# Token sums moved to GpSimd, first weight mix of a sevenfold product made earlier, and its parts combined and scaled straight after it

## The edit

- The four sums over token blocks are made by GpSimd; VectorE goes from the product straight to the split of z.
- The mix for the first pair of each sevenfold job stands on VectorE ahead of the low part of the unit four before the job, in place of one before it.
- VectorE (in super 0 ScalarE) empties the three parts that lie in the job banks behind the unit that ends each of them, ahead of the next low part, in place of 8 and 6 units before the job's end.
- In the last super all parts are combined and the four pieces squared and scaled after the low parts of all units of the last two wide jobs; before, half of it stood ahead of the last four of those low parts and the rest between the steps of the tail. The (0, 0) piece now takes the place of the outer sum, whose tile was exchanged with it.
- The gain row mlp_post is requested after 4 in place of 6 of the last eight units of w_down.

```diff
-                        mix_ahead_of[n - (len(PAIR_ORDER) if n > job.at else 1)] = r
+                        mix_ahead_of[n - len(PAIR_ORDER)] = r
...
-        outer_sum = wide_rows[:, 1, PIECES[1]]
+        outer_sum = wide_rows[:, 0, PIECES[0]]
...
-        def parts_emptied_with(job, n):
-            inner, outer = job.last - 3, job.last - 2
-            return {job.last - SPLIT_SLOTS: ((2, inner),), job.last - SPLIT_SLOTS + 2: ((0, outer), (1, outer))}.get(n, ())
+        def parts_ended_by(job, n):
+            return {(INNER, 2 * job.pairs - 2): (2,), (OUTER, 2 * job.pairs - 2): (0, 1)}.get(job.kinds[n - job.at], ())
...
-            loads(seven[-1].last + 6)
+            loads(seven[-1].last + 4)
...  (scalar: take_seven)
+                    for part in parts_ended_by(job, n) if s == 0 else ():
+                        bank, dst = sums_of_seven(job)[part]
+                        e.wait_ge(*unit_used.at(n))
+                        e.activation(dst, banks[:, bank, :], ACT.Copy).then_inc(*kept.inc((job.id, part)))
                     freed(n)
...
                     e.wait_ge(*inv_square_made.at(1))
+                    for half, c in ((1, 1), (0, 1), (1, 0), (0, 0)):
+                        e.wait_ge(*combined.at((half, c)))
+                        square_down(c, half)
...
-            square_combined(0, 1)
-            square_combined(0, 0)
             take_down(s, 2, 0)
             take_down(s, 3, 0)
-            square_combined(1, 1)
-            square_combined(1, 0)
...  (vector: take_up)
-                sums_over_tokens(s, c, v)
+                e.wait_ge(*product.at(("z", s, c)))
                 split(("z", s, c), "b", slice(k, k + 2), BOTH, v)
...
-            def combine_upper(job):
+            def combine_seven(job):
+                c22 = wide_rows[:, 1, PIECES[1]]
                 e.wait_ge(*unit_used.at(job.last))
                 e.wait_ge(*taken.at((job.id, 2)))
                 e.tensor_tensor(inner_sum, inner_sum, aux[:, 0, :], ALU.add).then_inc(*combined.inc("first"))
                 e.wait_ge(*combined.at("first"))
                 e.wait_ge(*taken.at((job.id, 1)))
                 e.tensor_tensor(cross_sum, cross_sum, inner_sum, ALU.add).then_inc(*combined.inc("second"))
+                e.tensor_tensor(inner_sum, inner_sum, outer_sum, ALU.add).then_inc(*combined.inc("third"))
                 e.wait_ge(*combined.at("second"))
-                e.tensor_tensor(inner_sum, inner_sum, outer_sum, ALU.add).then_inc(*combined.inc("third"))
+                e.tensor_tensor(c22, cross_sum, outer_sum, ALU.add).then_inc(*combined.inc((1, 1)))
                 e.wait_ge(*combined.at("third"))
                 e.tensor_tensor(inner_sum, inner_sum, aux[:, 2, :], ALU.add).then_inc(*combined.inc((0, 1)))
+                e.tensor_tensor(cross_sum, cross_sum, aux[:, 3, :], ALU.subtract).then_inc(*combined.inc((1, 0)))
                 e.wait_ge(*kept.at("second product"))
-                e.tensor_tensor(upper_left, aux[:, 0, :], value[:, 0, :], ALU.add).then_inc(*combined.inc((0, 0)))
-
-            def combine_lower():
-                e.tensor_tensor(outer_sum, cross_sum, outer_sum, ALU.add).then_inc(*combined.inc((1, 1)))
                 e.wait_ge(*combined.at((1, 1)))
-                e.tensor_tensor(cross_sum, cross_sum, aux[:, 3, :], ALU.subtract).then_inc(*combined.inc((1, 0)))
+                e.tensor_tensor(outer_sum, aux[:, 0, :], value[:, 0, :], ALU.add).then_inc(*combined.inc((0, 0)))
...  (vector: take_seven)
+                    for part in parts_ended_by(job, n) if s else ():
+                        bank, dst = sums_of_seven(job)[part]
+                        e.wait_ge(*unit_used.at(n))
+                        signal_before, event = seven[s - 1].freed[part]
+                        e.wait_ge(*signal_before.at(event))
+                        e.tensor_tensor(dst, dst, banks[:, bank, :], ALU.add).then_inc(*taken.inc((job.id, part)))
                     freed(n)
                     if n == job.at + 3:
                         split_sums(s, len(up[s]) - 1)
...
-                    if s == SUPERS - 1 and n == job.last - 4:
-                        combine_upper(job)
+                if s == SUPERS - 1:
+                    combine_seven(job)
+                    for half, c in ((1, 1), (0, 1), (1, 0), (0, 0)):
+                        scale_down(s, c, half)
...  (vector: after the last super)
-            add_down(s, 2, 0)
-            for c in range(3):
-                scale_down(s, c, 0)
-            add_down(s, 3, 0)
-            combine_lower()
-            scale_down(s, 3, 0)
+            take_down(s, 2, 0)
+            take_down(s, 3, 0)
             e.wait_ge(*product.at(("down", 0, 3)))
-            add_normed("pool", 0, ("down", 0, 3), lambda: scale_down(s, 0, 1))
+            add_normed("pool", 0, ("down", 0, 3), lambda: None)
             lows(after)
             mean_squares("pool", 0, ("pool", 0, 3))
             add_down(s, 2, 1)
             scale_rows("pool", 0, 1, "norm_a")
-            scale_down(s, 1, 1)
             scale_down(s, 2, 1)
...  (gpsimd)
+            def sums_over_tokens(s, c, z):
+                x11, x21, x12, x22 = (z[:, f, half * P:(half + 1) * P] for f in range(2) for half in BOTH)
+                s1, s2, s3, s4 = (token_sums[:, i, :] for i in range(4))
+                e.wait_ge(*product.at(("z", s, c)))
+                if s or c:
+                    e.wait_ge(*x_low.at(("z_sums", s, c - 1) if c else ("z_sums", s - 1, len(up[s]) - 1)))
+                e.tensor_tensor(s1, x21, x22, ALU.add).then_inc(*sums_made.inc(("first", s, c)))
+                e.tensor_tensor(s3, x11, x21, ALU.subtract).then_inc(*sums_made.inc(("third", s, c)))
+                e.wait_ge(*sums_made.at(("first", s, c)))
+                e.tensor_tensor(s2, s1, x11, ALU.subtract).then_inc(*sums_made.inc(("second", s, c)))
+                e.wait_ge(*sums_made.at(("second", s, c)))
+                e.tensor_tensor(s4, x12, s2, ALU.subtract).then_inc(*sums_made.inc((s, c)))
```

More of the change, by code:

```diff
@@ L1224, in take_seven @@
                         split_sums(s, len(up[s]) - 1)
[L1225 to L1228, removed]
                 if s == SUPERS - 1:
@@ L1233, in take_seven @@
                     e.wait_ge(*inv_square_made.at(1))
-            def square_combined(half, c):
-                e.wait_ge(*combined.at((half, c)))
-                square_down(c, half)
+                    for half, c in ((1, 1), (0, 1), (1, 0), (0, 0)):
+                        e.wait_ge(*combined.at((half, c)))
+                        square_down(c, half)
             highs(after + 6)
@@ L1800, in vector @@
             turned_piece("up", 1, 3)
[L1802 to L1813, removed]
             def split_sums(s, c):
@@ L1851, in take_down @@
                 scale_down(s, c, half)
-            def combine_upper(job):
-                upper_left = wide_rows[:, 0, PIECES[0]]
+            def combine_seven(job):
+                c22 = wide_rows[:, 1, PIECES[1]]
                 e.wait_ge(*unit_used.at(job.last))
@@ L2222, in gpsimd @@
                                         ALU.mult).then_inc(*row_gained.inc(("up", half, c)))
+                if (name, half) == (("up", "post"), 1):
+                    for s in range(SUPERS):
+                        for c, job in enumerate(up[s]):
+                            sums_over_tokens(s, c, value_of(job))
         for program in (sync, tensor, scalar, vector, gpsimd):
```

## The computation

```python
m = rms_norm(h, mlp_pre_gain[l])
z = jnp.square(jax.nn.relu(jnp.einsum("bsd,df->bsf", m, w_up[l])))   # 256 x 8192
z = jnp.einsum("bsf,fd->bsd", z, w_down[l])                          # 256 x 2048
h = h + rms_norm(z, mlp_post_gain[l])
...
# second block, first layer
hdn = rmsnorm(x, norm_a[i])
proj = hdn @ w_in_a[i]
```

## Where the time went without the edit

| what | us |
|---|---|
| median of 3 runs (lowest to highest) | 2020.92 (2020.07 to 2021.38) |
| time of the profiled execution / its span | 2020.92 / 2019.1 |
| PE busy in the span | 1986.5 |
| DVE busy in the span | 1580.7 |
| ACT busy in the span | 1076.9 |
| POOL busy in the span | 16.8 |
| DVE busy in 500 to 580 us (80 us), PE busy there | 67.38, 80.00 |
| the four token sums, one each (L1808, L1809, L1811, L1813) | 0.29, 0.28, 0.28, 0.29 |
| PE busy in 388 to 392 and 392 to 396 us | 2.49, 0.00 |
| PE busy in 1010 to 1020 and 1020 to 1030 us | 7.46, 7.00 |

### Profiler output for the unedited kernel

The page is one execution under the profiler, slowest core; times in us unless marked ns, Lnnn a source line. Parts: engine busy times, 40 slices in busy tenths (PEclk is TensorE's granted clock), DMA queues, the critical chain, the costliest instruction groups (busy, mean ns, idle before and its releaser), DMA issues.

```text
span 2019.1 us, 28522 instructions
## 1 busy us (share of the span) xinstructions
PE 1986.5 (98%) x11269; PEld 1739.1 (86%) x11269; DVE 1580.7 (78%) x2080; ACT 1076.9 (53%) x1485; POOL 16.8 (1%) x23
## 2 busy tenths in 40 slices
PE   7999999899999999999989999999999999999998
PEld 7999988788888888888868898888888888888887
DVE  6999976979798797978987766566577888888764
ACT  6767564655454554645555455455443545454543
POOL 0000002000000000000000000000000000000000
PEclk9999999999999999999989999999999999999999
DMA  8655563575765747557457565657566444555572
GB/s 296 188 178 168 182 236 125 175 251 165 221 217 158 241 136 249 191 171 242 126 173 234 190 207 178 202 174 239 188 193 185 153 158 159 165 161 173 174 263 84
DMA packets 305638, 382.19 MB, mean 189 GB/s; under 512 B 11673, under 2 KB 237241, under 8 KB 303968
## 3 DMA queue, kind: packets, MB, share of 16 engines
q1 hardware_dynamic: 305360, 380.30, 59.2%
q10 hardware_dynamic: 144, 0.07, 0.0%
HBM read 376.12 MB, written 4.19 MB: 188 GB/s over the span
## 4 chain that ended last, share of the span: by engine, by line
PE 93%; DVE 3%; DMA 1%; issue 1%; ACT 1%; SPq 0%; POOL 0%; ACTq 0%; POOLq 0%; DVEq 0%
PE job_banks L630 32%; PE job_banks L633 16%; PE job_banks L716 8%; PE job_banks L718 8%; PE job_banks L717 8%; PE job_banks L602 3%; PE job_banks L603 3%; PE job_banks L601 3%; PE aux_banks L921 2%; DVE weights_low L1515 1%; PE aux_banks L740 1%; PE aux_banks L741 1%; PE aux_banks L742 1%; PE job_banks L740 1%; PE job_banks L742 1%
## 5 line engine op out<-in xcount | busy, mean ns | idle before, releaser
L1515 DVE TENSOR_TENSOR weights_low<-raw_weights,weights_high 128x1024 fp32r<-128x1024 f32 (+1 forms) x696 | 817.6, 1200 | 310.5 <-ACT weights_high L992 308.2
L992 ACT ACTIVATE weights_high<-raw_weights 128x1024 fp32r<-128x1024 f32 (+1 forms) x696 | 706.8, 1036 | 462.0 <-PE job_banks L633 199.8
L630 PE MATMUL job_banks<-act_a,weights_high 128*128 128x512 f32 (+1 forms) x2000 | 590.3, 381 | 3.3 <-DVE act_a L1539 2.4
L633 PEld LDWEIGHTS job_banks<-act_a,weights_low 128*128 128x128 f32 x1880 | 347.8, 188 | 75.9
L633 PE MATMUL job_banks<-act_a,weights_low 128*128 128x256 f32 (+1 forms) x1880 | 368.6, 277 | 0.0
L630 PE MATMUL job_banks<-act_b,weights_high 128*128 128x512 f32 x1024 | 326.9, 400 | 0.0
L630 PEld LDWEIGHTS job_banks<-act_a,weights_high 128*128 128x128 f32 x2000 | 303.0, 190 | 5.3 <-issue 3.2
L633 PEld LDWEIGHTS job_banks<-act_b,weights_low 128*128 128x128 f32 x1024 | 192.3, 188 | 45.2
L633 PE MATMUL job_banks<-act_b,weights_low 128*128 128x256 f32 x1024 | 201.6, 278 | 0.0
L716 PE MATMUL job_banks<-weights_high,act_b 128*128 128x512 f32 x480 | 188.9, 393 | 5.5 <-DVE weights_low L1515 5.5
L718 PE MATMUL job_banks<-weights_high,act_b 128*128 128x512 f32 x480 | 187.6, 391 | 0.0
(11 more groups left out here) (190 smaller groups left out, 2392.6 us busy)
## 6 DMA issues: line engine op xcount, KB each, us to landing
raw_weights<-in_w_up SPq DMA_DIRECT2D x128, 512.0 KB, 5.5
raw_weights<-in_w_down SPq DMA_DIRECT2D x128, 512.0 KB, 4.5
raw_weights<-in_w_in_b SPq DMA_DIRECT2D x128, 512.0 KB, 4.3
raw_weights<-in_w_in SPq DMA_DIRECT2D x80, 512.0 KB, 3.6
raw_weights<-in_w_in_a SPq DMA_DIRECT2D x64, 512.0 KB, 5.0
raw_weights<-in_w_out SPq DMA_DIRECT2D x32, 512.0 KB, 5.2
raw_weights<-in_w_out_a SPq DMA_DIRECT2D x32, 512.0 KB, 4.3
raw_weights<-in_w_v SPq DMA_DIRECT2D x32, 512.0 KB, 4.4
```

The lines of the kernel that those rows point to most:

```text
L630: made = e.matmul(o_both, wh[:, k, f * P:(f + 1) * P], rhs, start=opens, stop=False)
L633: made = e.matmul(o[:, 0, low_toks], wl[:, k, f * P:(f + 1) * P], x[:, first + kt, 0, low_toks], start=False, stop=kt == job.tiles - 1)
L992: e.activation(high[:, s, 0:width], source_of(n), ACT.Copy).then_inc(*high_done.inc(n))
L1515: e.tensor_tensor(low[:, s, 0:width], source_of(n), high[:, s, 0:width].bitcast(F32), ALU.subtract).then_inc(*low_done.inc(n))
```

## Measured

New time over old: 1.0138, so slower.

The changed kernel takes 2047.67 us (median, 2046.73 to 2052.77) against 2021.15 us for the kernel before on the same chip: 1.0138 times as long over all runs, 95% interval 1.0119 to 1.0155 (the two medians alone give 1.0131). Its profiled execution has a span of 2047.0 us, 27.9 us more than before.

The account below looks back on a forecast made before the run. The prediction took TensorE to set the time nearly everywhere, stopping in the MLP only in super 0 and at the end. Its sum, 3.7 + 1.2 + 3.5 - 1 = 7.4 us, gave 2028 us, range 2020.5 to 2035.

Parts of the forecast that it names:

- the small terms: Terms the forecast summed: 3.7 and 1.2 us in super 0, 3.5 in the other seven, less 1 at the end.
- The additions: VectorE's emptying of three sevenfold-job parts, moved later in its list; the forecast's sum has no term for it.
- The other seven supers: VectorE only 0.30 us ahead at the last gather; TensorE waits an estimated 0.5 us in each, 3.5 us.
- Super 0: First mix, moved up, waits for the same transfer, low parts behind it; TensorE's stop grows about 3.7 us.
- The sums: Token sums on GpSimd: 0.3 us gained, 0.7 lost; VectorE loses 0.4 us a job, 1.2 more in super 0.
- The end: In the tail, TensorE's 5.49 us stop goes, but it only reaches the transposes earlier; 1 us gained.
- The strongest way to the other side: GpSimd hinders little, VectorE keeps its lead, most of the end's 5.49 us survives: 2016 us; chance of faster 0.14.

## Afterwards

### Why the prediction gave the right direction and a quarter of the size

The main cause of the 26.5 us is the place of three additions in VectorE's list, and the forecast of 7.4 us (2028 us, range to 2035) left them out. With the additions alone put back to where they had stood, the changed kernel took 2027.8 us instead of 2047.7; with the additions alone moved in the kernel before, in six of the seven supers that have them on VectorE, it took 2045.0 instead of 2021.5. The direction was right only for the small terms, which came to about 6 us together; three quarters of the loss came from a step that was not in the sum.

The words used here: the MLP is worked through in eight supers. Each has four jobs on w_up, then one sevenfold job of 16 weight units, then two wide jobs. VectorE adds three finished parts of the sevenfold job to running sums, out of the PSUM banks that the wide jobs write to next. VectorE makes a low part, 1.2 us, for each unit, eight units before TensorE uses it.

How they cost time: the list runs eight units ahead of TensorE. An addition written behind the step "unit n is used" therefore stands behind the low part of unit n + 7. Moved to the unit that ends its part, the addition that empties the bank of the inner part came behind the low parts of the four units of the next wide job (1.2 us each), most of which TensorE did not need yet, while that job's first matmul needed the bank at once. TensorE waited 2.8 us in each of seven supers (19.6 us in all), about 0.3 us more went in restarting, and once in the profile some 1.5 us in a lower clock. With the 0.2 us a super that are lost without these waits too (85.6 us from super to super with the additions put back, 85.4 before), these add up to the 24.3 us by which the seven distances between supers grew. The old place looked clumsy, since VectorE's list could come to the addition before TensorE had ended the part; but VectorE was behind there, so that the early place was never waited for (no idle time before any of the 21 additions), and it was the one that let the bank go in time.

Step by step:

- The additions. They had no term in the sum, and this is the step that failed: the forecast took their new place as free. It cost 19.9 us, the time that came back when they alone were put back.
- The other seven supers: TensorE waits 0.5 us in each, because VectorE is only 0.3 us ahead at the last gather (the addition that collects the product of an up job). This step failed too. The place was the wrong one: at the gather TensorE hardly ever waited (the only such stops outside super 0 were of 0.17 us, in single supers of two variants), and the 0.30 us are VectorE's wait for ScalarE ahead of one low part, not a lead measured at TensorE. The wait came 20 us later, at the bank of the first wide job, was 2.8 us long and had another cause. The prediction had asked whether VectorE as a whole fell behind; it had not walked its list to see what now stood ahead of each result that TensorE waits for. The trace of before held the numbers: 0.7 us for the addition, 1.2 us for each low part ahead of it, and the start of the wide job 1.8 us after the addition's end (in super 3 it ended at 667.36 + 0.68 us, and the wide job began at 669.79). The four low parts overlap a little and took 4.5 us from start to start; 4.5 less 1.8 is 2.7, and 2.8 us were measured.
- Super 0: the first mix, moved up, waits for the same transfer, and TensorE's stop grows by 3.7 us, with 1.2 us more for the sums. The mechanism was right: the mix waited 6.4 us where it had waited 2.1, ended at the same time as before (370.7 against 370.8 us for its start), and the low parts came behind it. Super 0 ended 4.4 us later. Putting the mix back, with the additions back too, brought super 0 forward by 3.9 us and was worth 2.8 us of time, since the early mix had given a little over 0.1 us back in each later super.
- The sums: made by GpSimd they cost VectorE more than they save, 0.4 us a job. Right in sign. VectorE gave up four operations (0.95 us from the first start to the split), but then waited 0.77 us for ScalarE, and its mix operations were stretched by 0.26 and 0.14 us. With sums on GpSimd and all else but the tail as before, the kernel took 2025.0 us, against 2021.8 with the sums on VectorE: 3.2 us, where the forecast had 4.7 (1.2 and 3.5). In the profiles 0.7 us of it lie in super 0 and 2.4 in the seven distances behind, not as a stop at the gather but as short slips inside the sevenfold job: TensorE's weight loads waited 0.3 us for a low part once in each of seven supers, which they did not with the sums on VectorE.
- The end: 1 us is gained, as VectorE's combining and scaling stand ahead of half 0's norm, so that TensorE only arrives earlier at the transposes. The reason held, the size was nearer zero: the kernel with the new tail alone took 2021.83 us against 2021.82. A stop of 5.5 us in the wide jobs became one of 1.0 us there and one of 6.3 us ahead of the transposes, which started at 1040.1 us in both. That is where the gain of removing the 5.5 us went, with the lower clock that had followed it (matmuls 0.43 us apart in place of 0.23).
- The strongest way to the other side (GpSimd hinders little, the spread mixes let VectorE keep its lead, and part of the 5.5 us is gained; 2016 us) did not come: with the additions alone put back, those three parts together cost about 6 us.

GpSimd and VectorE slow each other in this kernel: a mix operation on two SBUF inputs takes 1.48 us in place of 1.22 us, while GpSimd's third and fourth sums take 0.92 and 1.32 us in place of 0.46. The Trainium skill, "SBUF — State Buffer", section on the two separate sides, says that a VectorE operation with two SBUF inputs and a GpSimd operation that reads SBUF take a shared port pair by an exclusive lock, and that the later one waits in full. By that rule small GpSimd operations between long VectorE ones are stretched most, and the trace agrees: both engines' rows grew there, GpSimd's far more, and the fourth sum ended 0.32 us behind the mix operation that it ran beside (659.11 and 658.79 us).

What stays open: the time of the restart (0.3 us a stop) was not isolated. With the additions alone moved the kernel took 23.5 us more, with them alone put back 19.9 us less; the difference goes with the granted clock of single runs (0.991 to 0.994), and what decides it was not tested. Of the 3.2 us for the sums the runs do not say how much is ScalarE's wait and how much GpSimd's hindrance; nothing was run for that.

### What to carry to other kernels

When an operation moves in an engine's list, walk the list: for each result that the bottleneck engine waits for (a bank set free as much as an operand), count what now stands ahead of it. In a list that runs several units ahead, an operation put "where its input is ready" lands behind all that was made ahead, here 4.5 us of work that nobody needed yet; a share of busy time never shows this, since VectorE had become less busy. Moving work that waits on a transfer further up does not bring the transfer forward, and puts whatever used to fill the wait behind it (here 3.9 us in super 0, against 0.1 us gained in each super where the transfer was in time).

### What the hardware showed that was not expected

Stops of the same length did not cost the same. After stops of 2.7 to 2.8 us TensorE sometimes ran on at the higher and sometimes at the lower of its two levels (granted clock 1.00 and 0.83 over the 10 us around equal stops; 0.52 in the first 3 us behind one of them), which made that super 1.4 to 1.8 us longer, once 2.8 us; of six such stops with a full super behind them it was one, two or four, from one variant's profile to another. So variants with these stops scatter (the changed kernel over 6 us, with a mean granted clock of 0.991 in its longest run and 0.994 to 0.995 in the others; the kernel before over 1.4 us in the same call), and a small gain in one of them, 3.2 us in super 0, disappeared in its time. Differences of a few microseconds could be timed only after the stops had been taken out.
